# Up-projections of the MLP and both gated networks: weight tile stationary, units turned out in four banks, row factor applied there

## The diff under test

In 46 up-units (all 16 of the MLP, and 15 of the 16 of each gated network) the 128x128 weight tile becomes the stationary one and the activations move. `l_hi` and `l_lo` become one tensor, `l_both`, so that the high weight tile meets both in one matmul of 512 columns; the low weight tile meets `l_hi` alone, 256 columns. The unit comes out turned, 4 tiles of 128 columns, each in a bank of its own: one half holds the sum with `l_hi`, the other that with `l_lo`. ScalarE copies the second half out and VectorE adds the first. The row factor is now one along the free axis: in the MLP it moves behind the down-projection, squared; in the gated networks VectorE multiplies by a broadcast of it that is made once for each layer. The 8 transposes of each of these units are gone. The first up-unit of each gated network stays as it was. Accumulators of the down-units now alternate over all 8 banks.

```diff
-        lh = (sb("l_hi", [P, KT, TOK], F32R), sb("l_lo", [P, KT, TOK], F32R))
+        l_both = sb("l_both", [P, 2, KT, TOK], F32R)
+        lh = (l_both[:, 0], l_both[:, 1])
...
+        def mm_turned(pe, q, k, kts, banks, first, last):
+            pe.wait_ge(lo_done, 8 * q + k + 1)
+            hi = w_hi[:, k % RING, :].rearrange("p (a b) -> p a b", b=BW)
+            lo = w_lo[:, k % RING, :].rearrange("p (a b) -> p a b", b=BW)
+            for j, kt in enumerate(kts):
+                for t, bk in enumerate(banks):
+                    o = ps[:, bk, :].rearrange("p (a b) -> p a b", a=2)
+                    cols = slice(P * t, P * (t + 1))
+                    nc.tensor.matmul(o, hi[:, j, cols], l_both[:, :, kt, :], start=first and j == 0, stop=False)
+                    m = nc.tensor.matmul(o[:, 0, :], lo[:, j, cols], lh[0][:, kt, :], start=False, stop=last and j == len(kts) - 1)
+            m.then_inc(chunk_used, 1)
...
 PE, MLP group
-                    if b > 0:
-                        def hook(b=b):
-                            turn(pe, t + b - 1, hid, (rows_ready, r + b))
-                    mm_block(pe, q + b, u + b, b % 2, lh, ...)
+                    turned_block(pe, q + b, u + b, range(4) if b % 2 == 0 else range(4, 8), ...)
 PE, gated network
-                        mm_block(pe, q + 12 * g + 2 * j, ..., lh, k0=o, hook=None if first else before)
-                        mm_block(pe, q + 12 * g + 2 * j + 1, ..., lh, k0=o, hook=mine)
+                        turned_block(pe, q + 12 * g + 2 * j, u + 12 * g + 2 * j, range(4), k0=o)
+                        turned_block(pe, q + 12 * g + 2 * j + 1, u + 12 * g + 2 * j + 1, range(4, 8), k0=o)
...
 ACT, MLP group
-                    scaled(b, u + b, 8 * (q + b) + 8, lambda tt: hid[:, tt, :], ST["rstd"], b % 2, func=ACT.Relu)
+                    nc.scalar.activation(hid, ps[:, 4 * (b % 2):4 * (b % 2) + 4, TOK:2 * TOK], ACT.Copy).then_inc(mlp_a, 1)
                     split_hi(act, q + b, (12, 13))
-                    turn_hi(act, t + b, tiles(mh, 4 * b))
+                    nc.scalar.activation(mh[0][:, 4 * b:4 * b + 4, :], hid, ACT.Copy).then_inc(mlp_hi, 1)
 DVE, MLP group
-                    nc.vector.tensor_tensor(hid, hid, hid, ALU.mult).then_inc(rows_ready, 1)
+                    nc.vector.tensor_tensor(hid, ps[:, 4 * (b % 2):4 * (b % 2) + 4, 0:TOK], hid, ALU.add).then_inc(acc_free, 1)
+                    nc.vector.scalar_tensor_tensor(hid, hid, 0.0, hid, ALU.max, ALU.mult).then_inc(rows_ready, 1)
                     split_lo(dve, q + b, (12, 13))
-                    turn_lo(dve, t + b, tiles(mh, 4 * b))
+                    nc.vector.tensor_tensor(mh[1][:, 4 * b:4 * b + 4, :], hid, mh[0][:, 4 * b:4 * b + 4, :].bitcast(F32),
+                                            ALU.subtract).then_inc(mlp_lo, 1)
...
-                    add_x(q + 4 + b, u + 4 + b, b)
+                    for tt in range(2):
+                        o = xres[:, tt, BW * b:BW * (b + 1)]
+                        i = nc.vector.scalar_tensor_tensor(o, a[:, tt, :], rstd_sq[:, tt:tt + 1], o, ALU.mult, ALU.add)
 ACT, gated network
-                            scaled(0, 0, 8 * (q + b) + o + 8, lambda tt: hid2[:, tt, :], ST["rstd"], (u + b) % 2)
+                                nc.scalar.activation(z4, ps[:, 4 * val:4 * val + 4, TOK:2 * TOK], ACT.Copy).then_inc(z_a, 1)
 DVE, gated network
-                            split_lo(dve, q + b, range(o + 8, o + 14))
+                            split_lo(dve, q + b, range(o + 8, o + 12))
+                                nc.vector.tensor_tensor(z4, ps[:, 4 * val:4 * val + 4, 0:TOK], z4, ALU.add).then_inc(acc_free, 1)
+                                nc.vector.tensor_tensor(z4, z4, rbc.unsqueeze(1).to_broadcast([P, 4, TOK]), ALU.mult).then_inc(z_v, 1)
+                            split_lo(dve, q + b, (o + 12, o + 13))
```

More of the change, by code:

```diff
@@ L189, in build_program @@
         aux_in, lru_v, lru_a, rope_v, rope_a = [sem(n) for n in ("aux_in", "lru_v", "lru_a", "rope_v", "rope_a")]
+        mlp_a, mlp_hi, mlp_lo = sem("mlp_a"), sem("mlp_hi"), sem("mlp_lo")
+        rb_v, rb_pe, rb_a, z_a, z_v, conv_z, conv_d = [sem(n) for n in ("rb_v", "rb_pe", "rb_a", "z_a", "z_v", "conv_z", "conv_d")]
         row0_pe, row0_free = [sem(n) for n in ("row0_pe", "row0_free")]
@@ L194, in build_program @@
             ("mean", "root", "rstd", "mean2", "root2", "rstd2", "rstd12", "rq", "rkv", "tmp0", "tmp1", "tmp2"))}
+        rstd_sq = ST["rq"]
         ssp = st[:, 24:32].rearrange("p (a b) -> p a b", a=2)
@@ L236, in build_program @@
         ybuf = view(main, 5120, 2, BW)
-        hid = view(main, 6144, 2, BW)
+        hid = view(main, 6144, 4, TOK)
+        junk_x = [main[:, 7168 + BW * j:7168 + BW * (j + 1)] for j in range(2)]
         gwide = late[:, 0:D]
@@ L331, in mm_half, with turned_block @@
             return m
+        def mm_turned(pe, q, k, kts, banks, first, last):
[9 more added lines that the diff above has]
+            m.then_inc(chunk_used, 1)
+        def turned_block(pe, q, u, banks, k0=0, need=None, hook=None):
+            wait(pe, acc_free, u - 1)
+            for c in range(NCH):
+                if need is not None and c % 2 == 0:
+                    pe.wait_ge(need[0], need[1] + c // 2 + 1)
+                mm_turned(pe, q, k0 + c, (2 * c, 2 * c + 1), banks, c == 0, c == NCH - 1)
+                if hook is not None:
+                    hook(c)
         def mm_rows(pe, q, k, lhs, kts, out, first, last, w=BW, free=None):
@@ L372, in mm_block, with turn @@
                     each(c)
-        def turn(pe, t, rows, ready, n=4):
+        def turn(pe, t, rows, ready, n=4, tp=None):
             pe.wait_ge(*ready)
@@ L381, in turn @@
                 for tt in range(2):
-                    m = nc.tensor.transpose(tp4[:, j, tt * P:(tt + 1) * P], rows[:, tt, j * P:(j + 1) * P], ident[:])
+                    m = nc.tensor.transpose((tp4 if tp is None else tp)[:, j, tt * P:(tt + 1) * P], rows[:, tt, j * P:(j + 1) * P], ident[:])
             m.then_inc(tp_done, 1)
@@ L629, in build_program @@
         hid2 = view(main, 4096, 2, BW)
+        z4 = view(main, 4096, 4, TOK)
+        tp_first = ps[:, 2:4, :].rearrange("p a (b c) -> p (a b) c", b=2)
+        rb, rbc = view(main, 9472, 2, P), main[:, 9728:9984]
+        FFN_ACC = ((0, 1, 2, 3), (0, 2, 3, 1))
         cg, cv = view(main, 5120, 4, TOK), view(main, 6144, 4, TOK)
@@ L655, in build_program @@
         U_B, U_C, U_M, U_O, U_MLP = 6, 9, 12, 36, 40
-        T_CMP, T_MIX, T_O, T_MLP = 4, 5, 9, 13
+        T_CMP, T_MIX, T_O = 4, 5, 9
         ua = units_a()
@@ L669, in build_program @@
         U_AB, U_ABO, U_F0, U_CD, U_CDO, U_F1 = 72, 83, 90, 114, 127, 134
-        T_X1, T_PU, T_F0, T_CD, T_F1 = 29, 33, 35, 51, 59
+        T_X1, T_PU, T_F0, T_CD, T_F1 = 13, 17, 19, 20, 28
+        O_ACC = (0, 1, 0, 3)
         def conv_tiles(g, j, val):
@@ L1088, in hook, with mlp_group @@
                         turn(pe, T_O + b - 1, xres[:, :, BW * (b - 1):BW * b], (acc_free, U_O + b))
-                mm_block(pe, Q_O + b, U_O + b, b % 2, mh, need=(lhs_ready, T_MIX) if b == 0 else None, hook=hook)
-            def mlp_group(q, u, t, r, first=False, last=False):
+                mm_block(pe, Q_O + b, U_O + b, O_ACC[b], mh, need=(lhs_ready, T_MIX) if b == 0 else None, hook=hook)
+            def mlp_group(q, u, r, first=False, last=False):
                 for b in range(4):
                     hook = None
-                    if b > 0:
-                        def hook(b=b):
-                            turn(pe, t + b - 1, hid, (rows_ready, r + b))
[L1097 to L1100, removed]
+                    if first and b == 0:
+                        def hook(c):
+                            if c == 1:
+                                turn(pe, T_O + 3, xres[:, :, 3 * BW:4 * BW], (acc_free, U_O + 4))
+                    turned_block(pe, q + b, u + b, range(4) if b % 2 == 0 else range(4, 8), hook=hook,
+                                 need=(lhs_ready, T_O) if first and b == 0 else None)
@@ L1101, in mlp_group @@
                 for b in range(4):
                     hook = None
[L1103 to L1106, removed]
+                    if last and b > 0:
                         def hook(b=b):
-                            turn(pe, t + 3 + b, xres[:, :, BW * (b - 1):BW * b], (merged, 9 + b))
-                    mm_block(pe, q + 4 + b, u + 4 + b, b % 2, mh, need=(lhs_ready, t) if b == 0 else None, hook=hook,
-                             hook_at=3 if last and b > 0 else 1)
@@ L1112, in _ @@
-            mlp_group(Q_MLP, U_MLP, T_MLP, 0, first=True)
+                            turn(pe, T_X1 + b - 1, xres[:, :, BW * (b - 1):BW * b], (merged, 9 + b))
+                    mm_block(pe, q + 4 + b, u + 4 + b, O_ACC[b] if last else b, mh, need=(mlp_lo, r + 1) if b == 0 else None,
+                             hook=hook, hook_at=3)
+            mlp_group(Q_MLP, U_MLP, 0, first=True)
             with pe.Fori(1, 3) as g:
```

(142 more changed lines are left out.)

3 lines of the change are left out of this document (2 added, 1 removed).

## The program it belongs to

```python
# first block: the MLP, width 8192
h = rms_norm(x, norm_mlp[layer])
x = x + jnp.square(jax.nn.relu(h @ w_mlp_in[layer])) @ w_mlp_out[layer]

# second block: two layers, each with a gated network, up 2048 -> 2 x 4096
h = rms_norm_2(x, ffn_pre_g[layer])
f = channel_mixer(h, ffn_up[layer], ffn_conv_w[layer], ffn_conv_b[layer], ffn_down[layer])
x = x + rms_norm_2(f, ffn_post_g[layer])

def channel_mixer(h, up, conv_w, conv_b, down):
    hid = causal_dwconv(h @ up, conv_w, conv_b)      # 3 taps along the tokens
    gate, val = jnp.split(hid, 2, axis=-1)
    return (jax.nn.gelu(gate, approximate=True) * val) @ down
```

## Where the time went without the edit

| | |
|---|---|
| median of 3 runs | 3301.69 us (3299.92 to 3302.66) |
| the profiled execution: its own time, its span | 3299.02 us, 3297.2 us |
| TensorE clock granted, mean | 0.999 |
| busy: PE, PEld, DVE, ACT, POOL | 99%, 83%, 58%, 49%, 6% |
| DMA | 608.64 MB, 185 GB/s mean |

### One profiled run, no edit

The page is one execution under the profiler, slowest core; times in us unless marked ns, Lnnn a source line. Parts: engine busy times, 40 slices in busy tenths (PEclk is TensorE's granted clock), DMA queues, the critical chain, the costliest instruction groups (busy, mean ns, idle before and its releaser), DMA issues.

```text
span 3297.2 us, 40529 instructions
## 1 busy us (share of the span) xinstructions
PE 3271.3 (99%) x15370; PEld 2724.9 (83%) x15370; DVE 1902.4 (58%) x2400; ACT 1618.4 (49%) x2308; POOL 181.4 (6%) x194
## 2 busy tenths in 40 slices
PE   9999999999999999999999999999999999999999
PEld 7888888888888888888978888888888878888887
DVE  6566555555554545455565675655665757664655
ACT  6555543444543444344444465545555746553553
POOL 0022200100000000001000200000010020000000
PEclk9999999999999999999999999999999999999999
DMA  7845666666666666665656566666656546666665
GB/s 249 243 128 154 173 184 192 192 186 201 183 189 191 187 191 187 193 185 175 197 157 192 165 189 188 187 191 186 185 181 193 164 140 193 184 187 193 185 184 159
DMA packets 323911, 608.64 MB, mean 185 GB/s; under 512 B 19468, under 2 KB 46424, under 8 KB 323120
## 3 DMA queue, kind: packets, MB, share of 16 engines
q1 hardware_dynamic: 320256, 594.05, 60.3%
q0 software_dynamic: 3504, 12.52, 1.4%
HBM read 603.22 MB, written 3.28 MB: 184 GB/s over the span
## 4 chain that ended last, share of the span: by engine, by line
PE 96%; DVE 2%; ACT 1%; DMA 1%; issue 0%; POOL 0%; SPq 0%; DVEq 0%; ACTq 0%
PE ps L310 28%; PE ps L312 28%; PE ps L311 28%; PE ps L382 2%; PE ps L328 2%; PE ps L330 1%; PE ps L329 1%; PE ps L485 1%; PE ps L509 1%; DVE w_lo L296 1%; DMA raw<-w_in 1%; PE ps L474 0%; ACT w_hi L285 0%; PE ps L511 0%; PE ps L1219 0%; PE ps L487 0%
## 5 line engine op out<-in xcount | busy, mean ns | idle before, releaser
L296 DVE TENSOR_TENSOR w_lo<-raw,w_hi 128x1024 fp32r<-128x1024 f32 (+3 forms) x1138 | 1367.3, 1239 | 752.1 <-ACT w_hi L285 734.8
L285 ACT ACTIVATE w_hi<-raw 128x1024 fp32r<-128x1024 f32 (+3 forms) x1138 | 1143.8, 1044 | 655.9 <-DMA raw<-w_mlp_out 127.8
L310 PE MATMUL ps<-w_hi,l_hi 128*128 128x512 f32 (+3 forms) x2732 | 1060.2, 388 | 3.7 <-DVE w_lo L296 3.0
L312 PE MATMUL ps<-w_hi,l_lo 128*128 128x512 f32 (+3 forms) x2732 | 1049.7, 384 | 0.0
L311 PE MATMUL ps<-w_lo,l_hi 128*128 128x512 f32 (+3 forms) x2732 | 1048.7, 384 | 0.0
L310 PEld LDWEIGHTS ps<-w_hi,l_hi 128*128 128x128 f32 x2732 | 513.1, 188 | 103.7 <-DVE w_lo L296 4.4
L312 PEld LDWEIGHTS ps<-w_hi,l_lo 128*128 128x128 f32 x2732 | 512.8, 188 | 101.0
L311 PEld LDWEIGHTS ps<-w_lo,l_hi 128*128 128x128 f32 x2732 | 513.3, 188 | 95.7
L310 PE MATMUL ps<-w_hi,m_hi 128*128 128x512 f32 (+1 forms) x1476 | 573.4, 388 | 2.9 <-ACT main L1395 2.9
L312 PE MATMUL ps<-w_hi,m_lo 128*128 128x512 f32 (+1 forms) x1476 | 570.1, 386 | 0.0
L311 PE MATMUL ps<-w_lo,m_hi 128*128 128x512 f32 (+1 forms) x1476 | 569.8, 386 | 0.0
(11 more groups left out here) (339 smaller groups left out, 1995.1 us busy)
## 6 DMA issues: line engine op xcount, KB each, us to landing
raw<-ffn_up SPq DMA_DIRECT2D x256, 512.0 KB, 3.8
raw<-w_in SPq DMA_DIRECT2D x176, 512.0 KB, 3.7
raw<-w_mlp_in SPq DMA_DIRECT2D x128, 512.0 KB, 3.8
raw<-w_mlp_out SPq DMA_DIRECT2D x128, 512.0 KB, 3.9
raw<-ffn_down SPq DMA_DIRECT2D x128, 512.0 KB, 3.9
raw<-ab_w_in SPq DMA_DIRECT2D x64, 512.0 KB, 3.6
raw<-w_branch SPq DMA_DIRECT2D x48, 512.0 KB, 3.9
raw<-cd_w_in SPq DMA_DIRECT2D x40, 512.0 KB, 3.8
```

What stands on the lines that cost most here:

```text
L285: nc.scalar.activation(w_hi[:, k % RING, 0:n], raw[:, k % RING, 0:n], ACT.Copy).then_inc(hi_done, 1)
L296: nc.vector.tensor_tensor(w_lo[:, k % RING, 0:n], raw[:, k % RING, 0:n], w_hi[:, k % RING, 0:n].bitcast(F32), ALU.subtract).then_inc(lo_do ...
L310: nc.tensor.matmul(o, xh, hi[:, j, :], start=first and j == 0, stop=False)
L312: m = nc.tensor.matmul(o, xl, hi[:, j, :], start=False, stop=last and j == len(kts) - 1)
```

## Expected

The prediction took TensorE to bound the kernel nearly everywhere, at 96% of the chain of waits. From 3301.7 us it took 40 us for removed turns and added 19 us for shorter matmuls: 3281 us, range 3270 to 3297 us.

## Timing with the edit

About level: a run takes 0.3% less time than it did.

| | before | after |
|---|---|---|
| median, measured side by side (8 runs each) | 3299.89 us | 3290.91 us |
| lowest to highest | 3298.30 to 3302.66 | 3287.72 to 3293.36 |
| span of the profiled execution | 3297.2 us | 3289.1 us |
| busy: PE, PEld, DVE, ACT | 3271.3, 2724.9, 1902.4, 1618.4 us | 3262.1, 2757.9, 1998.2, 1618.4 us |

The ratio is 0.997, with a 95% interval of 0.9961 to 0.998: 9.0 us less. The forecast was 3281 us, from 3301.7 us, thus 21 us less; under half of that came, and 3290.9 us lies inside the stated range of 3270 to 3297 us.

The account below looks back on a forecast made before the run.

Parts of the forecast that it names:

- TensorE bounds the kernel, and ScalarE's and VectorE's new work does not count: Whole kernel: TensorE is 96% of the chain of waits; work moved to ScalarE and VectorE adds no new wait of note.
- The main cause of the gain, 46 turns of 8 transposes gone, 40 us: TensorE's stream in the up-units: 46 turns removed, each 0.87 us of the chain, together 40 us less.
- The shorter matmuls, a loss of 19 us: Turned units: four 512- and four 256-column matmuls replace six of 512; a k-tile goes from 1.361 to 1.387 us, losing 19 us.
- The way to the other side: Turned units' 256-column matmuls: unhidden 0.19 us tile load makes each cost 0.19, not 0.12 us; 206 us, kernel 3487 us; slower 0.10.

## Looking back

### Why the prediction was right in direction and more than twice too large in size

The kernel became 9.0 us faster (3299.9 to 3290.9 us) because 46 turns, of 8 transposes each, no longer take TensorE's time, 40 us by the trace, while the matmuls of the turned units cost 31 us more than the old ones. The forecast was 21 us: 40 less 19.

**TensorE bounds the kernel, and ScalarE's and VectorE's new work does not count: right.** TensorE is 96% of the chain of waits before and after. VectorE is busy for 96 us more, and TensorE waits for none of it in the turned units.

**The main cause of the gain, 46 turns of 8 transposes gone, 40 us: right.** With 8 spare transposes (of the identity, read by nobody) put into each of the 43 turned units that have none, and all else left as changed, the kernel took 3321.1 us, 19.5 us more than the kernel before and some 28 us more than the changed one. One spare turn takes 0.87 us, the price of a real one; 43 of them are 37 us, and 10 us of these came back because the matmuls around them ran closer together (see below). 46 x 0.87 = 40 us.

**The shorter matmuls, a loss of 19 us: this is the step that failed.** It took a pair of a 512- and a 256-column matmul to cost the sum of what each costs in a stream of its own kind, 0.2268 + 0.120 = 0.347 us. That holds in 3 of the 8 groups of turned units (four in the MLP, two in each gated network), from the turn in their first turned unit on. In the other five a pair takes 0.3533 us. Over the 2944 pairs the records give 0.3508 us on average: 2944 x 0.3508 = 1033 us where the old 4416 matmuls of 512 columns took 4416 x 0.2268 = 1001.5 us, a loss of 31 us and not of 19. So 40 - 31 = 9 us are left; the spans of the two profiles differ by 8.1 us and the times by 9.0 us.

**Part of the gain was luck.** A unit before the change cost 96 x 0.2268 + 0.87 = 22.6 us. After it, a unit costs 64 x 0.3533 = 22.6 us in the slow rhythm and 64 x 0.3467 = 22.2 us in the fast one. So the five slow groups gained next to nothing, and most of the 9 us comes from the three groups that happened to keep a turn in their first turned unit. With every pair at 0.3533 us the same sum would leave 40 - 39 = 1 us. The forecast had no term for this.

**What the slower rhythm is.** The runs point to a state of TensorE's own stream. One spare transpose at the start of each of the three slow MLP groups brought a pair from 353 to 347 ns for the rest of the group, and the group's up-units from 90.4 to 89.0 us, with the clock at 1.00 and the work of the other engines unchanged. In the second group of each gated network one transpose did not do it, and eight did; with all five slow groups so treated the span was 3281.3 us against 3289.1 us, and the median 5.9 us below that of the changed kernel run beside it. The extra time is between the start of a long matmul and that of the short one behind it (233 to 241 ns against 230 in the MLP groups). Issuing the four long and then the four short matmuls of a k-tile gave a third rhythm, 351 ns for a long and a short one in nearly all groups, and no gain over the changed kernel (3293.1 us, 0.9974 of the kernel before, where the changed one has 0.997). What inside TensorE sets the state, and why one transpose is enough in one place and not in another, is open.

**The way to the other side, a tile load of 0.19 us that the short matmul cannot hide: it did not come.** The short matmul is followed by the next long one after 0.112 to 0.120 us in both rhythms, though the load of the tile for that next one is recorded with 0.188 us. The Trainium skill (TensorE: Matmul & The Clock Gate, "Step-by-step: what each phase is for") says that the next tile's weights load while the present tile's matmul runs; the trace agrees, as all but six of the loads start 2 to 5 ns after the start of the matmul before. The same page ("Back-to-back issue gap") gives N / 2.4 + 2.5 ns for isolated warm matmuls, thus 215.8 ns and 109.2 ns for 512 and 256 columns, and an estimate by it puts the loss at 4 x (215.8 + 109.2) - 6 x 215.8 = 5 ns per k-tile, 4 us in all. Here the streams run at 226.8 and 120 ns and the mixed one at up to 353.3 ns for the pair, so the measurement decides, and the loss was 31 us.

### What to carry to other kernels

When matmuls of one length are replaced by a mix of two, price the mix from a mix: the sum of two pure streams was 12 us too low here, in a change worth 9 us. When TensorE is the bound and waits for nothing, compare the distances between starts, stretch by stretch, before looking at other engines: a steady offset of 7 ns in 347 shows in no list of waits. Transposes that run inside a full stream cost their whole time (0.11 us each here), so avoiding them pays, but only by the difference: 0.87 us for a unit's eight, against 0.4 us (fast rhythm) or 0.8 us (slow) that the unit's matmuls cost more.

### What the runs showed of the hardware that was not expected

- A stream of alternating 512- and 256-column matmuls, each with a fresh 128x128 tile, has at least two steady rhythms: 346.7 and 353.3 ns for a pair (the second in steps of 350, 361 and 349 ns). It keeps one for hundreds of matmuls, over units, loop turns and banks, and both profiles of the changed kernel show the same one in every unit, but for some eight fast pairs at the start of the third MLP group in one of them.
- A single 128x128 transpose in the stream can change it to the faster one, and eight can change it either way: of the 43 spare turns three led to 353 ns and the others to 347.
- Blocks of four long and four short matmuls run at 1403 ns, 16 ns more than 4 x 226.8 + 4 x 120.
